# Hybrid decoder trunk with PEER experts: weights laid out by chunk, another order of work ahead of the first expert rows, and single slots at the end

**Trace summary.** The page is one execution under the profiler, slowest core; times in us unless marked ns, Lnnn a source line. Parts: engine busy times, 40 slices in busy tenths (PEclk is TensorE's granted clock), DMA queues, the critical chain, the costliest instruction groups (busy, mean ns, idle before and its releaser), DMA issues.

```text
span 1577.2 us, 12300 instructions
## 1 busy us (share of the span) xinstructions
PE 1342.7 (85%) x3482; PEld 608.3 (39%) x3482; DVE 1023.5 (65%) x2674; ACT 490.3 (31%) x1179; POOL 574.8 (36%) x516
## 2 busy tenths in 40 slices
PE   7889889998897787898988778999889777777777
PEld 3454334553342333443443334454333333233223
DVE  2136768786447775887446777787546777777543
ACT  2433334562222224552212232563213222322111
POOL 0003334342434333444334433435335434443431
PEclk9999989999999999999999999999999989999999
DMA  9905999999999999999999999999999999999995
GB/s 344 314 1 202 413 402 407 417 419 412 412 414 419 421 403 358 420 410 418 409 413 417 420 404 376 416 411 404 413 413 389 421 420 421 419 420 420 421 420 213
DMA packets 111250, 609.72 MB, mean 387 GB/s; under 512 B 10576, under 2 KB 12880, under 8 KB 45520
## 3 DMA queue, kind: packets, MB, share of 16 engines
q0 software_dynamic: 73728, 536.90, 83.1%
q1 hardware_dynamic: 36736, 71.34, 12.4%
q10 hardware_dynamic: 720, 0.71, 0.2%
HBM read 607.87 MB, written 1.05 MB: 386 GB/s over the span
## 4 chain that ended last, share of the span: by engine, by line
PE 52%; DMA 35%; DVE 6%; issue 4%; ACT 3%; POOL 0%; SPq 0%; DVEq 0%; ACTq 0%; POOLq 0%
DMA rows<-experts,ids 26%; PE even L862 19%; PE mm L743 15%; PE odd L862 12%; DMA weights<-w_in 5%; DMA weights<-w_query 3%; DVE rows L1096 3%; PE mm L801 1%; PE tp L850 1%; DMA rows<-w_in 1%; ACT diags L703 1%; PE odd L819 1%; PE tp L809 1%; PE tp L790 1%; PE tp L768 0%
## 5 line engine op out<-in xcount | busy, mean ns | idle before, releaser
L565 POOL DMA_INDIRECT rows<-experts,ids x512 | 574.6, 1122 | 972.1 <-PE even L862 427.5
L1096 DVE SCALAR_TENSOR_TENSOR rows<-rows,h_ffn 128x1024 f32<-128x1024 f32 x512 | 627.0, 1225 | 381.4 <-DMA rows<-experts,ids 378.5
L862 PE MATMUL odd<-rows,diags 128*128 128x512 f32 x1024 | 498.8, 627 | 93.1 <-ACT diags L703 92.7
L862 PE MATMUL even<-rows,diags 128*128 128x512 f32 x1024 | 498.1, 618 | 33.2 <-ACT diags L703 32.9
L862 PEld LDWEIGHTS odd<-rows,diags 128*128 128x128 f32 x1024 | 194.9, 199 | 362.8 <-issue 207.9
L862 PEld LDWEIGHTS even<-rows,diags 128*128 128x128 f32 x1024 | 193.4, 196 | 271.6 <-issue 209.8
L703 ACT ACTIVATE diags<-cst,w_now 128x128 f32<-128x128 f32 x512 | 183.2, 391 | 211.5 <-DVE w_now L1090 209.9
L696 ACT ACTIVATE gelus<-dots 128x4 f32<-128x4 f32 x128 | 26.2, 205 | 474.1 <-DVE rows L1096 473.6
L743 PE MATMUL mm<-weights,act_t 128*128 128x512 f32 (+1 forms) x208 | 104.7, 593 | 37.1 <-issue 26.4
L743 PE MATMUL mm<-weights,h_ffn 128*128 128x512 f32 x176 | 94.7, 628 | 23.3 <-issue 20.5
L696 ACT ACT_TABLE_LOAD x56 | 71.8, 1283 | 1.0
(11 more groups left out here) (126 smaller groups left out, 883.7 us busy)
## 6 DMA issues: line engine op xcount, KB each, us to landing
weights<-w_in SPq DMA_DIRECT2D x16, 1024.0 KB, 16.2
rows<-w_in SPq DMA_DIRECT2D x6, 2048.0 KB, 16.2
weights<-w_out SPq DMA_DIRECT2D x12, 1024.0 KB, 17.4
weights<-w_query SPq DMA_DIRECT2D x12, 1024.0 KB, 17.4
rows<-experts,ids POOLq DMA_INDIRECT x512, 14.1
rows<-w_out SPq DMA_DIRECT2D x2, 2048.0 KB, 20.4
rows<-w_query SPq DMA_DIRECT2D x2, 2048.0 KB, 19.9
weights<-w_in SPq DMA_DIRECT2D x1, 2048.0 KB, 22.2
```

Source lines behind the costliest of these rows:

```text
L565: pool.indirect_dma_start(out=rows[:, n % RING, :], out_offset=None, in_=experts, in_offset=bass.IndirectOffsetOnAxis(ap=ids[:, n:n + 1], ...
L862: ins = nc.tensor.matmul(pairs[s % 2][c][:, :], diags[:, n % DIAGS, :], rows[:, n % RING, D + CW * c:D + CW * c + CW], start=(j == 0), sto ...
L1096: nc.vector.scalar_tensor_tensor(part, part, 1.0, h_ffn[:, m // SLOTS % 2, :], ALU.mult, ALU.mult, accum_out=dots[:, m % DOTS:m % DOTS + 1 ...
```

**Starting point.**

| | us |
|---|---|
| median of 3 runs (lowest, highest) | 1580.01 (1578.56, 1582.81) |
| the profiled execution, its own time | 1578.97 |
| span of its trace | 1577.2 |

**Task.**

```python
for l in range(DEPTH):
    h = rms_norm(x, attn_norm[l])
    x = x + (even_mixer if l % 2 == 0 else odd_mixer)(h, ...)
    h = rms_norm(x, ffn_norm[l])
    x = x + peer_ffn(h, peer_w_query[l], peer_sub_keys[l], peer_down[l], peer_up[l])

def peer_ffn(h, w_query, sub_keys, expert_down, expert_up):
    q = (ht @ w_query).reshape(T, PEER_HEADS, 2, PEER_QUERY_DIM // 2)
    s = jnp.einsum('thpd,hpnd->thpn', q, sub_keys)
    s1, i1 = lax.top_k(s[:, :, 0], 16); s2, i2 = lax.top_k(s[:, :, 1], 16)
    cand = (s1[..., :, None] + s2[..., None, :]).reshape(T, PEER_HEADS, 256)
    top_s, pos = lax.top_k(cand, 16)          # idx: the experts, g = softmax(top_s)
    a = gelu(einsum('cd,chkd->chk', x, expert_down[idx]))
    return einsum('chk,chkd->cd', g * a, expert_up[idx])
```

**Modification.** Weight matrices are rearranged on the host so that each chunk is contiguous in each partition: a half is one run of 8 KB per partition instead of four of 2 KB. The first chunk is loaded as two halves, and PE starts on the first. The identity matrix comes by a DMA of its own, ahead of the other constants. In the prelude the chunks with heads (0, 1, 3, 4) come first, then the forget gate, then the values (2); chunks 5 and 6 lie between heads 1 to 8, and the first halves of the output projection between heads 13 to 16. The kept chunk of stage 1 is 2 instead of 4, and moves behind the first scores. The first query product is 128 columns wide instead of 256, for head 0 alone, and the other 384 columns follow; the ids of head 0 come in two parts of 8, and POOL starts on the first. ACT takes a square root whose result nobody reads ahead of the square of the second norm. At the end, slots 504 and 505 are weighted as a pair and 506 to 511 singly; the sum of stage 3 begins with x as a product with the identity, so that the result needs a copy instead of an addition, by DVE and ACT, half each. The core of the diff:

```diff
+FOURS = TOTAL - 8
+LAST = FOURS - 4
+BATCHES = [(n, n + BATCH) for n in range(0, FOURS, BATCH)] + [(FOURS, FOURS + 2)] + [(n, n + 1) for n in range(FOURS + 2, TOTAL)]
+BATCH_OF = {n: b for b, (first, end) in enumerate(BATCHES) for n in range(first, end)}
...
+    o += [mm(("proj", 0, 3)), *heads_of(0, 3), mm(("proj", 0, 4)), *heads_of(0, 4), mm(("proj", 0, 7)), ("sq", 1, 1), ("fz", 0), ("rs", 1, 1)]
+    v_a = ("proj", 0, 2)
+    o += [*qk(0), *qk(4), mm(v_a, 0, 3), ("fe", 0), ("fl", 0), *qk(1), mm(v_a, 3, 5), *qk(5), mm(v_a, 5, 7), ("dc", 0), ("de", 0), mm(v_a, 7, 8), ("ev", 0, 2)]
...
+    companions = [mm(("proj", 0, c), k, k + 1) for c in (5, 6) for k in range(KT)]
+    for i in range(HEADS + 3):
+        if i < HEADS:
+            o += [("S", 0, i), ("mx", 0, i), ("ex", 0, i)]
+        if i:
+            o += companions[:2]
+            del companions[:2]
+        if i == 4:
+            o += [("ev", 0, 5)]
+        if i == 8:
+            o += [("ev", 0, 6), ("ga", 0)]
+        if 2 <= i < HEADS + 2:
+            o += [("pt", 0, i - 2), ("pc", 0, i - 2)]
+        if i in (6, 7, 9, 10):
+            o += qk({6: 2, 7: 6, 9: 3, 10: 7}[i])
+        if 3 <= i:
+            o += [("pv", 0, i - 3)]
+        if i == 11:
+            o += [("no", 0, 0)]
+        if i == 12:
+            o += [("at", 0, 0), ("ae", 0, 0)]
+            companions = [mm(("out", 0, c), k, k + 1) for c in range(2) for k in range(4)]
+        if i >= HEADS:
...
+          mm(("out", 0, 1), 6, 8), ("xr", 0, 1), ("sqrt", 0), ("sq", 0, 2)]
+    kept = ("proj", 1, 2)
+    o += [mm(("wq", 0, 0), 0, 4), ("tu", 0, 2, 1), ("te", 0, 2, 1), ("rs", 0, 2), mm(("wq", 0, 0), 4, 8), ("ev", 0, "wq0"),
+          ("tu", 1, 1, 0), ("te", 1, 1, 0), ("pq", 0, 0), ("pe", 0, 0), ("tu", 1, 1, 1), ("sc", 0, 0), ("se", 0, 0), ("te", 1, 1, 1)]
+    o += [("tk", 0, 0, part) for part in range(6)] + [("hf", 0)] + [("tk", 0, 0, part) for part in (6, 7)]
+    o += [mm(("wq", 0, 2)), ("ev", 0, "wq2"), mm(("wq", 0, 1)), ("ev", 0, "wq1")]
+    o += [("pq", 0, 4), ("pe", 0, 4), ("sc", 0, 4), ("se", 0, 4), mm(kept), ("ge", 0, 0), ("ev", 1, 2)]
+    o += [("pq", 0, 1), ("pe", 0, 1), ("sc", 0, 1), ("se", 0, 1), ("pq", 0, 2), ("pe", 0, 2), ("pq", 0, 3), ("pe", 0, 3), mm(("proj", 1, 5)), ("ev", 1, 5)]
...
+            if SLOTS * s + k < LAST:
+                steps.append(("slot", SLOTS * s + k))
+                steps += at[k]
+    steps += [("diag", n) for n in range(LAST + 1, FOURS)] + [("up", n) for n in range(LAST, FOURS)]
+    for b in range(FOURS // BATCH, len(BATCHES)):
+        first, end = BATCHES[b]
+        steps += [("dot", m) for m in range(first, end) if m >= LAST + LEAD]
+        steps += [("gelu", b), ("weigh", b)] + [("diag", n) for n in range(first, end)] + [("up", n) for n in range(first, end)]
+    return steps + [("cl", 3)]
...
-    order = [(("proj", 0, c), 0, KT, place) for c, place in ((0, 0), (1, 1), (2, 2), (7, 9), (3, 3), (4, 4), (5, 5), (6, 6))]
+    order = [(("proj", 0, c), 0, KT, place) for c, place in ((0, 0), (1, 1), (3, 2), (4, 3), (7, 9), (2, 4), (5, 5), (6, 6))]
...
-KEPT = {("proj", 1, c): ("proj", 0, c) for c in (4, 5, 6, 7)}
+KEPT = {("proj", 1, c): ("proj", 0, c) for c in (2, 5, 6, 7)}
...
-                return (0, CW // 2) if use[2] == 0 else (CW // 2, CW)
+                return (0, P) if use[2] == 0 else (P, CW)
...
-            return m[a * P:b * P, first:first + w].rearrange("(kt p) n -> p kt n", p=P)
+            return m[:, KT * first + a * w:KT * first + b * w]
+        def halves_of(s, g):
+            if s == 0 and g in (0, 4):
+                return (0, 2) if g == 0 else (2, 4)
...
+                if use == ("proj", 0, 0):
+                    sp.dma_start(flat_at[place][:, 0:4 * w], chunk_source(use, 0, 4)).then_inc(first_in, 16)
+                    sp.dma_start(flat_at[place][:, 4 * w:KT * w], chunk_source(use, 4, KT)).then_inc(weights_in[place], 16)
+                else:
+                    sp.dma_start(flat_at[place][:, 0:(b - a) * w], chunk_source(use, a, b)).then_inc(weights_in[place], 16)
+                if use == ("proj", 0, 7):
...
+            for c in range(2):
+                sp.wait_ge(end_ready[c], 1)
+                sp.dma_start(out[P:2 * P, CW * c:CW * c + CW], x[:, 1, CW * c:CW * c + CW]).then_inc(out_written, 16)
...
-            final = {0: ("out", 0, 0), 1: ("out", 0, 1), 2: ("wq", 0, 0), 3: ("wq", 0, 1), 4: ("proj", 0, 4), 5: ("proj", 0, 5)}
+            final = {0: ("out", 0, 0), 1: ("out", 0, 1), 2: ("wq", 0, 0), 3: ("wq", 0, 1), 4: ("proj", 0, 2), 5: ("proj", 0, 5)}
             for n in range(TOTAL):
-                if n % TK == 0:
+                if n == 0:
+                    pool.wait_ge(first_ids, 1)
+                elif n == 8 or n % TK == 0:
...
+                    if s or c > 1:
+                        act.wait_ge(rope_ready, s + (l == 0 and c > 1))
...
+                if name == "sqrt":
+                    nc.scalar.activation(spare[:, :], eps, ACT.Sqrt)
+                elif name == "sq":
...
+                first, end = BATCHES[b]
+                a = first % DOTS
+                act.wait_ge(dots_done, end)
+                nc.scalar.activation(gelus[:, a:a + end - first], dots[:, a:a + end - first], ACT.Gelu).then_inc(gelu_done, 1)
...
+            act.dma_start(ident, consts[:, C_ID:C_ID + P]).then_inc(ident_in, 16)
+            act.dma_start(cst[:, P:C_END], consts[:, P:C_END]).then_inc(consts_in, 16)
...
+            act.wait_ge(up_done, TOTAL)
+            nc.scalar.copy(x[:, 1, CW:2 * CW], pairs[1][1][:, :]).then_inc(end_ready[1], 1)
...
+                    if use == ("proj", 0, 0) and k == 0:
+                        pe.wait_ge(first_in, 16)
...
+                    if s == 3:
+                        for c in range(2):
+                            mm.wait_evacuated(pe, ("out", s, c))
+                            nc.tensor.matmul(pairs[s % 2][c][:, :], ident, x[:, 1, CW * c:CW * c + CW],
+                                             start=True, stop=False, skip_group_check=True)
...
+                    if n == TOTAL - 1 and c == 0:
+                        ins.then_inc(half_sum, 1)
...
+                elif (s, h) == (0, 0):
+                    hot = first_hot[:, :].rearrange("p (h a b) -> p h a b", h=2, a=8)
+                    if part == 2:
+                        combinations()
+                        link(nc.vector.max(place_v[:, 0:8], cand[:, :]))
+                        link(nc.vector.max_index(best_i[:, 0:8], place_v[:, 0:8], cand[:, :]))
+                    elif part == 3:
+                        split_ids(0, 8)
+                    elif part == 4:
+                        look_up(l, 0, 8, hot)
+                    elif part == 5:
+                        write_ids(s, h, 0, 8, hot).then_inc(first_ids, 1)
+                        dve.wait_ge(first_ids, 1)
+                    elif part == 6:
+                        link(nc.vector.match_replace(rest[:, :], place_v[:, 0:8], cand[:, :], -BIG))
+                        link(next8(place_v, best_i, rest[:, :]))
+                        negate_best(h)
+                        split_ids(8, TK)
+                    else:
+                        look_up(l, 8, TK, hot)
+                        write_ids(s, h, 8, TK, hot).then_inc(ids_ready, 1)
...
+                elif name == "cl" and s == 3:
+                    dve.wait_ge(half_sum, 1)
+                    nc.vector.tensor_copy(x[:, 1, 0:CW], pairs[1][0][:, :]).then_inc(end_ready[0], 1)
...
+    def by_chunk(w, chunks):
+        tiles = w.reshape(KT, P, -1).transpose(1, 0, 2)
+        return np.concatenate([tiles[:, :, first:first + n].reshape(P, KT * n) for first, n in chunks], axis=1)
...
-        "w_in0": con(a(ev_w_in)[0]), "fbias": con(a(ev_forget_bias)[0]),
+        "w_in0": by_chunk(a(ev_w_in)[0], CHUNKS[0]), "fbias": con(a(ev_forget_bias)[0]),
```

More of the change, by code:

```diff
@@ L188, in beside @@
     if f == 1:
-        put(0, ("hm", 1, 4))
         k = chunk(("proj", 1, 0), 3, 1)
@@ L200, in beside @@
             put(k - 1 + n, ("qe", 1, g))
-        k = chunk(("proj", 1, 2), k, 1)
-        put(k, ("ev", 1, 2))
+        k = chunk(("proj", 1, 4), k, 1)
+        fox = heads_of(1, 4, k)
         for n, g in enumerate((2, 6, 3, 7)):
@@ L848, in phase @@
                     tp.wait_room(pe, use)
-                    for i in range(4):
-                        ins = nc.tensor.matmul(tp.bank(use)[:, i * NK:(i + 1) * NK], q_t[0:HD, 4 * g + i, :],
-                                               keys[:, 4 * g + i, :], start=True, stop=True)
+                    for i in range(b - a):
+                        ins = nc.tensor.matmul(tp.bank(use)[:, i * NK:(i + 1) * NK], q_t[0:HD, a + i, :],
+                                               keys[:, a + i, :], start=True, stop=True)
                     ins.then_inc(tp.filled(use), 1)
```

204 lines of the change are left out of this document (92 added, 112 removed).

**Forecast.** A prelude, a stream bound by the DMA engines and a tail: -2.8 - 5.4 - 5.2 - 3.7 + 2 - 10 - 7.4 = -32.5 us against 1578.97 is 1546.5, median 1547.5, said as 1548; range 1537 to 1563.

**Outcome.** Change in run time: -1.8%.

The changed kernel takes 1551.64 us (median of 4 runs, 1549.38 to 1552.0), the kernel before beside it 1579.43 (1578.56 to 1582.81). The ratio is 0.9816, with a 95% interval from 0.9804 to 0.9828, so 27.8 us less. The profiled execution's span is 1549.8 us. The forecast of 1548 was 3.6 us low, inside its range of 1537 to 1563. Of the three signs by which the prediction wanted to be called wrong, two came: the thirteenth gather is after 156, and new dips of the DMA rate lie where PE is full. The third came in part: one window with weights stayed at 412 GB/s.

A forecast was written before the change was run, and what follows sets the result against it.

The forecast's parts named there:

- three signs: Forecast wrong if thirteenth gather comes after 156, weight windows stay at 412, or new dips come where PE is at 100%.
- step (b): Prelude attention: removed waits and moved transposes, less the gate's stall of 4.3 us and 1 us lying open; 5.4 us off.
- (a): Prelude start: the first projection matmul waits for 1.05 MB less to be loaded; 2.8 us off, bounds 0 and 3.5.
- (c): Prelude, from x complete to first scores in SBUF: 10.7 us becomes 5.3 us; 5.2 us off (3 to 6).
- (d): Prelude, from first scores to first gather: work moved behind the ids or halved; 3.7 us off (3 to 4).
- Is the stream fed?: Start of the stream: slot 0 at 150, thirteenth gather at 152, the queue just holds; 2 us lost, bounds 0 and 8.
- The bytes: Weight loads in the stream: 44.0 MB in 8 KB runs cost what gathers cost; 10 us off, bounds 0 and 14.
- The tail: From the last row to the end: only one slot and a bank's copy stay open; 7.4 us off (6 to 8).
- (1): Rival on weight loads: they get no cheaper, since runs are cut again or HBM is the cost; 1558, chance 0.20.
- (3): Rival on weight loads: 8 KB runs at equal distances in HBM collide, so the kernel is slower; 1601, chance 0.03.
- (4): Rival on the prelude: the new order stalls more than counted, attention gains 0 with the gate in the way; 1554, chance 0.10.
- (2): Rival on the stream: it starves, PE sets the pace from slot 0, gaining 10 us instead of 15; near 1556, chance 0.17.

The follow-up runs named there:

- e9: The changed kernel with the old row layout and the last slots weighted in fours again, so nearly only the prelude's new order is left; 1570.97 us.
- e4: The changed kernel with the gate's addition and reciprocal moved behind the last maximum of attention instead of behind the eighth; 1541.88 us.
- e6: e4 with the steps of prelude chunks 5 and 6 spread so that PE has them until head 12; 1540.19 us.
- e8: The changed kernel with the first head's ids in one part again, all eight steps ahead of the first gather; 1551.59 us.
- e5: The changed kernel with 16 empty columns behind each k-tile: weights still contiguous to 3%, but in runs of 2 KB; 1562.09 us.
- e2: The changed kernel with the weight matrices row by row again, in 2 KB runs; 1563.92 us.
- e3: The kernel before the change with the new weight layout alone; 1566.53 us.
- e1: The changed kernel with all slots weighted in fours again, so no single slots at the end; 1558.66 us.
- e11: The changed kernel with the last two chunks of the next pass's projection moved behind slot 0 and the first four dots moved earlier; 1552.08 us.
- e13: e6 with DVE's attention and selection steps put ahead of each slot's dot; 1536.62 us.
- e7: The changed kernel with the thirteen heads of the first three stages spread over 28 slots instead of 22; 1549.83 us.

**Why the prediction was right, and where it was not.**

Cut at the first gather and at the last dot, the two traces give the forecast's own three parts:

| part of the span | forecast, us | measured, us |
|---|---|---|
| up to the first gather | -17.1 | -13.1 |
| first gather to last dot | +2 - 10 = -8.0 | -7.5 |
| last dot to the end | -7.4 | -6.9 |

So nearly the whole miss is the prelude, and there it is step (b). That the total came so near is in part luck. With the old layout (e9) the first gather is only 10.8 us earlier, 6.3 short of the forecast; the layout gave back 2.2 us of that by faster landings, a term that the prediction did not have. In the stream, too, the order lost 3.1 us (e9) instead of 2, and the layout gave 10.6 instead of 10.

**(a) First matmul.** Forecast 2.8; e9 shows 2.9 by the order of the loads, and the layout adds 1.2: 4.0 together, so the step itself was sized right, and the faster landing came on top.

**(b) Attention.** This term was mis-sized most. Forecast 5.4, measured 0.4: x came 4.4 us earlier, of which (a) took 4.0; in e9, without the layout, x came 2.2 us earlier and (a) alone gave 2.9. The old waits went and the gate's wait came, 3.7 us for 4.3. Missing was the price that the prediction itself had read in the earlier trace rows after other waits: at half speed the same steps cost twice. It charged that to the waits removed and not to the one added. In e4 the wait goes and x gains 5.0 us; in e6, with companions beside the last heads, x gains another 4.3. Together that is 9.3 us, where the gate's stall was priced at 4.3: the difference is the 5.0 us that the step fell short.

**(c) x to scores.** Forecast 5.2, measured 5.1 (x at 109.19, scores near 114.8). Right, and it is most of what x to the seventeenth gather lost, from 64.8 to 58.6 us.

**(d) Scores to first gather.** Forecast 3.7, measured 3.6, but worth nothing: e8 gives 3.2 us of it back and loses no time.

**Is the stream fed?** The prediction said that the queue just holds, with 2 us lost. The times of its steps were missed: slot 0 was forecast at 150 and the thirteenth gather at 152, they came at 154.65 and 156.88, and the ninth and eleventh, counted as in time, waited 3.12 and 7.30 us for PE. PE's work after x was counted well (40 us forecast; 40.3 measured, from 114.34, behind the first scores, to 154.65), but x was late. The queue held all the same: from 130 to 180 us the engines move 418 GB/s. What the new order loses, 3.1 us by e9, and the 3.2 us of the ids in e8, is lost later; for e8 the windows show it between 250 and 300 us. The prediction had no term for that stretch.

**The bytes.** The row that decided, 2.63 against 2.44 us per MB, was right; now it is 2.42. The Trainium skill, DMA: Bandwidth & Descriptors, section Specifications, has 512 B as the least size for line rate, so 2 KB runs should cost nothing. The runs disagree: e5, where only the runs are 2 KB, loses 10.4 us by the medians. From the first gather to the last dot the layout is worth 8.7 us (e2), 10.6 (e9) and 11.5 (e3 against the kernel before), so the 10 were well sized; 0.21 us per MB for 44 MB give 9.2. The upper bound of 14 was misread: it set the rate of 120 us against the bytes of 100; for equal windows it is 1.9 us, or 11.7 for 44 MB. And shorter landings were put at nothing, where they count twice: the prelude waits for its loads (first gather 2.2 us later in e9 than with the layout), and with 2 KB runs PE waits ahead of projection steps between 170 and 230 us. How much of the 10 us is the price per MB and how much those waits, no run separates.

**The tail.** 6.9 us in the trace, 7.4 forecast; 5.5 of it by the single slots (e1).

**The rivals.** (1), bytes no cheaper, is refuted by e2, e3 and e5. (3), a collision of 8 KB runs, did not happen: SP's queue is at the gathers' price. (4), step (b) at 0, happened almost to the letter, with its gain missing; its time of 1554 was not reached, as the layout gave more than its 10 us. (2) was right that PE times the gathers from slot 0 on (the seventeenth gains 10.6 us, not 13.1), and wrong that the stream starves for it: the DMA engines stayed full, and e11 moves the first sum by some 9 us to no effect.

**What to carry to other kernels.**

In this kernel neither an earlier first gather (3.2 us, e8) nor an earlier first sum (9 us, e11) changed the time. Before an early start is given a price, look whether the DMA engines are full there already, and follow the lead in bytes from window to window to the stretch that takes it back, here 250 to 300 us. A wait put in front of TensorE cost more than itself here: the steps behind it ran at a granted clock of 0.56, and with companions through the whole stretch (e6) the clock stayed at 1.00 from 70 to 90 us and x came 4.3 us sooner. And lay weights out so that a DMA reads them in runs as long as those of the transfers they share the engines with: 2.42 instead of 2.63 us per MB.

**What the hardware showed that I had not expected.**

Beside a stream of 8 KB gathers, a 1 MB load in 2 KB runs lands in 16 to 17 us and in 8 KB runs in 9.3 us, though its bytes cost only 8% less. The Trainium skill, DMA: Bandwidth & Descriptors, section Queues, rings and completion order, says that each DMA engine takes turns between the queues, and switches only behind a packet, which there is a group of typically 9 to 17 descriptors. If the pieces of 2 and 8 KB that the profile counts are such descriptors, and a packet holds as many of either, the queue with small ones gets less in each turn. The landings of this case and of e5 agree with that, but no run shows the turns themselves.

Weights that land sooner also bring the stream to its next obstacle sooner: the changed kernel was ahead of the one before by 21.8 us at the 49th gather (259.44 against 281.28) and by 10.5 at the 53rd (280.48 against 290.95). Against e9, which has the new order and the old layout, the lead is 13.5 us (272.98) and then 2.6 (283.09). The timeline of the changed kernel shows what lies in between:

```profile
264.26 1.22 DVE L1200 SCALAR_TENSOR_TENSOR rows<-rows,h_ffn 128x1024 f32<-128x1024 f32 x1 [2.58 <-DMA rows<-experts,ids]
...
266.46 0.51 ACT L704 ACTIVATE probs<-probs,neg_max 128x256 f32<-128x256 f32 x1 [6.51 <-DVE neg_max L1132]
...
267.41 3.78 PE L924 MATMUL even<-rows,diags 128*128 128x512 f32 x4 [5.42 <-ACT diags L751]
...
271.46 0.94 POOL L605 DMA_INDIRECT rows<-experts,ids  x1 [8.26 <-PE even L924]
```

A dot waits for its row, a head's maximum stands behind it on DVE, ACT waits 6.51 us for that with the next diagonal queued behind, PE idles 5.42 us, its four matmuls then take 3.78 us instead of 1.98, and the next gather is 8.26 us late. e13, which takes the dot out of this chain, is 3.6 us faster than e6 by the medians; why the first stretch resists both e7 and e13 is open.
